# A feed-forward down projection turned by token, with split operands, and a convolution that reads PSUM

**Profiler page.** How to read it: one execution, slowest core, us unless ns; L and a number is a source line. 1 busy time by engine, 2 the same in 40 slices (tenths; PEclk the granted TensorE clock), 3 DMA queues, 4 the chain that set the end, 5 groups by cost and what they waited for, 6 DMA issues and landing times.

```text
span 375.5 us, 6868 instructions; the slowest of 8 cores (373.2 to 375.5 us)
## 1 busy us (share of the span) xinstructions
PE 367.2 (98%) x2860; PEld 341.6 (91%) x2860; DVE 210.1 (56%) x473; ACT 127.5 (34%) x234; POOL 35.8 (10%) x68
## 2 busy tenths in 40 slices
PE   7999999999999999999999999999999999999993
PEld 7888888888799999989999999999999999999993
DVE  1896539930234688888888534263775555520003
ACT  3870131120214446566555620313443232330001
POOL 4333021000060000000000000013000000000000
PEclk9999999999999999999999999999999999999997
DMA  7999621291095997777857588996889886669801
GB/s 176 302 307 313 152 53 33 79 300 70 4 321 141 263 335 232 225 75 202 208 197 226 138 260 318 295 288 209 290 292 300 281 296 223 247 215 288 284 0 56
DMA packets 11870, 79.76 MB, mean 212 GB/s; under 512 B 2640, under 2 KB 3792, under 8 KB 7360
## 3 DMA queue, kind: packets, MB, share of 16 engines
q1 hardware_dynamic: 7632, 74.73, 62.5%
q10 hardware_dynamic: 3440, 2.58, 3.2%
q0 software_dynamic: 768, 2.02, 2.2%
HBM read 78.09 MB, written 1.24 MB: 211 GB/s over the span
## 4 chain that ended last, share of the span: by engine, by line
PE 96%; DMA 2%; DVE 1%; ACT 0%; issue 0%
PE ps L1074 26%; PE ps L1294 20%; PE ps L1000 12%; PE ps L1055 12%; PE ps L1310 10%; PE ps L1262 4%; PE ps L1140 3%; PE ps L1171 3%; PE ps L1161 2%; DMA x_raw<-x_keys 2%; PE ps L1268 1%; PE ps L1062 0%; PE ps L1212 0%; DVE y_t L976 0%; DVE sub L905 0%; PE ps L1041 0%
## 5 line engine op out<-in xcount | busy, mean ns | idle before, releaser
L1074 PE MATMUL ps<-h,ring 128*128 128x131 f32 (+2 forms) x640 | 79.6, 278 | 0.0
L1074 PEld LDWEIGHTS ps<-h,ring 128*128 128x128 f32 x640 | 75.2, 189 | 2.9 <-issue 2.3
L1294 PE MATMUL ps<-h,ring 128*128 128x131 f32 x672 | 75.9, 275 | 0.0
L1294 PEld LDWEIGHTS ps<-h,ring 128*128 128x128 f32 x672 | 75.8, 190 | 0.0
L1310 PE MATMUL ps<-g_t,ring 128*128 128x129 f32 x352 | 39.5, 274 | 0.0
L1310 PEld LDWEIGHTS ps<-g_t,ring 128*128 128x128 f32 x352 | 39.4, 191 | 0.0
L961 DVE SCALAR_TENSOR_TENSOR conv<-up_x,conv_p,conv 128x131 f32<-128x131 f32 x88 | 27.4, 353 | 13.8 <-ACT conv L609 13.0
L609 ACT ACTIVATE conv<-up_x,conv_p 128x131 f32<-128x131 f32 x44 | 19.5, 489 | 44.3 <-DVE up_x L951 44.3
L1055 PE MATMUL ps<-w_lo,x_hi 128*128 128x512 f32 x64 | 25.3, 396 | 0.0
L1055 PE MATMUL ps<-w_hi,x_hi 128*128 128x512 f32 x64 | 25.3, 395 | 0.0
L1055 PE MATMUL ps<-w_hi,x_lo 128*128 128x512 f32 x64 | 25.3, 395 | 0.0
(11 more groups left out here) (214 smaller groups left out, 534.4 us busy)
## 6 DMA issues: line engine op xcount, KB each, us to landing
ring<-w_in SPq DMA_DIRECT2D x11, 2048.0 KB, 13.8
ring<-w_up SPq DMA_DIRECT2D x11, 2048.0 KB, 10.8
ring<-w_dn SPq DMA_DIRECT2D x8, 1408.0 KB, 8.2
ring<-w_br SPq DMA_DIRECT2D x3, 2048.0 KB, 12.1
ring<-w_out SPq DMA_DIRECT2D x2, 2048.0 KB, 10.7
x_raw<-x_keys SPq DMA_DIRECT2D x7, 513.5 KB, 7.7
ring<-w_key SPq DMA_DIRECT2D x8, 256.0 KB, 8.1
x_str<-x_keys ACTq DMA_DIRECT2D x1, 524.0 KB, 6.3
```

Source lines behind the costliest of these rows:

```text
L1074: t = M(out, w[:, k, ct * P:(ct + 1) * P], x[:, k, cols], start=(k == 0), stop=(k == count - 1))
L1294: t = M(tiles(UP_BANKS[n % 4], 2, NQ)[:, i, :], panel(p, KT)[:, k, (2 * (n % 2) + i) * P:(2 * (n % 2) + i + 1) * P], h2[:, k, :], start=(k ...
```

**Starting point.**

| | us |
|---|---|
| median of 3 runs | 376.97 (376.45 to 377.38) |
| profiled execution, span of the slowest core | 375.5 |
| spans of the 8 cores in it | 373.2 to 375.5 |

**Reference program.**

```python
def conv_ffn(h, prefix, w_up, conv_w, conv_b, w_down):
    up = h @ w_up                                  # 1024 -> 2 * 2816
    T = up.shape[1]
    ext = jnp.concatenate([prefix.astype(up.dtype), up], axis=1)
    c = conv_b + sum(ext[:, j:j + T] * conv_w[j] for j in range(CONV_WIDTH))   # 3 taps
    gate, val = jnp.split(c, 2, axis=-1)
    return (jax.nn.gelu(gate) * val) @ w_down, ext[:, -(CONV_WIDTH - 1):]

def layer(...):
    ...
    x = x + rms_norm(mixed, g_mix_post)
    f, conv_state = conv_ffn(rms_norm(x, g_ffn_pre), conv_prefix, w_up, conv_w, conv_b, w_down)
    x = x + rms_norm(f, g_ffn_post)
    return x, pool_state, k, vv, v, conv_state
```

**Modification.** The down stage is computed by token: the gated activations are the stationary operand, 512 output features are the moving columns, and two banks hold the two halves of 128 tokens by 1024 features, summed over 22 groups of rows. Eighteen groups are computed as three products of split operands (`g_hi`, `g_lo`, `down_hi`, `down_lo`); groups 12, 15, 18 and 21 are computed in fp32 unsplit. ScalarE makes the high parts, VectorE `g_lo`, and GpSimd alone the low parts of w_down, one instruction of 128x1024 for each of the 18 groups. The high parts of the first eight groups are made during the up stage. GpSimd's program has `conv_out`'s store, with a wait for the last of the 22 copies into `tails`, right behind the low part of group 0. The sample token's down product moves to VectorE, 22 multiply-adds of 128x1024 in PSUM; a low part of w_down also waits for the sample's multiply-add of the same group. From the seventh pair on, ScalarE and VectorE read the up tiles in PSUM, and the row scale is in `h2n` instead; a bank is free once its convolution is done. The residual is turned by 8 transposes on TensorE after the fifth pair. The squares of a token are summed by ScalarE as it squares each half, and the output is stored by token in two halves. The first panel of w_down has a buffer of its own and is loaded during the up stage.

```diff
+DN_ROWS = PANEL // D
+DN_PANELS = -(-FT // DN_ROWS)
+NPANEL = W_DN + DN_PANELS - 1
+
+
+DN_PLAIN = (12, 15, 18, 21)
+DN_SPLIT = tuple(f for f in range(FT) if f not in DN_PLAIN)
+DN_LAST = 3
+NHI = 11
+UP_EARLY = 6
+
+EARLY_HI = {12: (0,), 13: (1,), 14: (2,), 15: (3,), 18: (4,), 19: (5,), 20: (6,), 21: (7,)}
+EARLY_SUM = {12: (0,), 13: (1,), 14: (2,), 15: (3,), 18: (4,), 19: (5,), 20: (6,), 21: (7,)}
+FIRST_DN_AT = W_UP + 6
+TURN_AT = 4
...
-            pool.wait_ge(tail_made, 1)
-            pool.dma_start(conv_out, tails[:, :, :]).then_inc(conv_stored, 16)
-            for d in range(1, KT - 1):
-                square_sum(sub_sq[:, d:d + 1, HALO:], 4 + KT + d + 1, 2 + KT - 1 + d)
+
+            def low_weights(f):
+
+                pool.wait_ge(dhi_made, DN_SPLIT.index(f) + 1)
+                pool.wait_ge(smp_made, f + 1)
+                G.tensor_tensor(down_lo(f), down_weights(f), down_hi(f)[:, :].bitcast(F32), ALU.subtract).then_inc(dlo_pool, 1)
+
+            for f in DN_SPLIT:
+                low_weights(f)
+                if f == DN_SPLIT[0]:
+                    pool.wait_ge(tail_made, FT)
+                    pool.dma_start(conv_out, tails[:, :, :]).then_inc(kv_stored, 16)
...
+            def high_gated(n):
+
+                act.wait_ge(g_made, n + 1)
+                A(g_hi[:, n, :], g_t[:, n, 0:P], ACT.Copy).then_inc(ghi_made, 1)
+
+            def high_weights(f):
+
+                m = DN_SPLIT.index(f)
+                act.wait_ge(*down_in(f))
+                if m >= NHI:
+                    act.wait_ge(dn_ps, DN_SPLIT[m - NHI] + 1)
+                A(down_hi(f)[:, :], down_weights(f), ACT.Copy).then_inc(dhi_made, 1)
...
-                act.wait_ge(up_left, 2 * n + 2)
-                act.wait_ge(state_made, 1)
+                if n < UP_EARLY:
+                    act.wait_ge(up_left, n + 1)
+                else:
+                    act.wait_ge(up_ps, n + 1)
+                act.wait_ge(state_made, 4)
                 if n >= 2:
                     act.wait_ge(g_made, n - 1)
+                A(tails[:, 2 * n:2 * n + 2, 0:3], up_of(n)[:, :, P:NQ], ACT.Copy).then_inc(tail_made, 1)
                 for i in range(2):
                     t = 2 * n + i
-                    A(conv[n % 2][:, i, :], up_x[:, t, 2:UX], ACT.Identity, bias=conv_p[:, t, 3:4], scale=conv_p[:, t, 2:3]
+                    A(conv[n % 2][:, i, :], up_of(n)[:, i, HALO:NQ], ACT.Identity, bias=conv_p[:, t, 3:4], scale=conv_p[:, t, 2:3]
                       ).then_inc(conv_a, 1)
+                if n >= 2 and n - 2 in DN_SPLIT:
+                    high_gated(n - 2)
                 if n >= 1:
                     act.wait_ge(conv_2, 2 * n)
                     A(conv[(n - 1) % 2][:, 0, :], conv[(n - 1) % 2][:, 0, :], ACT.Gelu_apprx_tanh).then_inc(gelu_made, 1)
+                if n == TURN_AT + 1:
+                    act.wait_ge(x1t_ps, 1)
+                    for c in range(2):
+                        A(half(x1_tok, c), bank(TURN_BANKS[c]).rearrange("p (k n) -> p k n", n=P), ACT.Copy).then_inc(x1t_left, 1)
+                for f in EARLY_HI.get(n, ()):
+                    high_weights(f)
             act.wait_ge(conv_2, 2 * FT)
             A(conv[(FT - 1) % 2][:, 0, :], conv[(FT - 1) % 2][:, 0, :], ACT.Gelu_apprx_tanh).then_inc(gelu_made, 1)
+            for n in (FT - 2, FT - 1):
+                if n in DN_SPLIT:
+                    high_gated(n)
+            for f in DN_SPLIT:
+                if f not in [e for n in EARLY_HI for e in EARLY_HI[n]]:
+                    high_weights(f)
             act.preload_act_table_set("natural_log_exp_and_others")
-            A(tails[:, :, :], up_x[:, :, UX - TAIL:UX], ACT.Copy).then_inc(tail_made, 1)
-            for d in range(KT):
-                act.wait_ge(dn_ps, d + 1)
-                A(sub_sq[:, d, HALO:], bank(d % 4)[:, 0:P + 1], ACT.Square).then_inc(subsq_made, 1)
-            rstd(2)
+            act.wait_ge(smp_made, FT)
+            A(smp_sbuf, smp_sum().rearrange("p b (k n) -> p (b k) n", n=P), ACT.Copy).then_inc(smp_made, 1)
+            act.wait_ge(smp_ps, 1)
+            A(sq_smp[:, :], bank(4)[:, 0:KT], ACT.Square, accum_out=sum_smp[:, :]).then_inc(subsq_made, 1)
+            act.wait_ge(ss_ps, 3)
+            A(rs_smp[:, :], bank(5)[:, 0:1], ACT.Ln, bias=eps[:, :], scale=1.0 / D).then_inc(rln_made, 1)
+            act.wait_ge(rln_made, 3)
+            A(rs_smp[:, :], rs_smp[:, :], ACT.Exp, scale=-0.5).then_inc(rstd_made, 1)
+            for c in range(2):
+                act.wait_ge(dn_half, c + 1)
+                act.wait_ge(subsq_made, 4 + KT + 1 + c)
+                A(sq_tok[:, :], bank(DN_BANKS[c]), ACT.Square, accum_out=sum_tok[:, c:c + 1]).then_inc(subsq_made, 1)
+            act.wait_ge(subsq_made, 4 + KT + 3)
+            act.wait_ge(scaled, 5)
+            A(rs_out[:, 1:2], sum_tok[:, 1:2], ACT.Ln, bias=rs_out[:, 0:1], scale=1.0 / D).then_inc(rln_made, 1)
+            act.wait_ge(rln_made, 4)
+            A(rs_out[:, 1:2], rs_out[:, 1:2], ACT.Exp, scale=-0.5).then_inc(rstd_made, 1)
...
+            def sample_down(f):
+
+                x1 = g_t[:, f, P:P + 1]
+                w = down_weights(f).rearrange("p (b n) -> p b n", b=2)
+                dve.wait_ge(*down_in(f))
+                dve.wait_ge(g_made, f + 1)
+                if f == 0:
+                    t = V.tensor_scalar(smp_sum(), w, x1, None, ALU.mult)
+                else:
+                    dve.wait_ge(smp_made, f)
+                    t = V.scalar_tensor_tensor(smp_sum(), w, x1, smp_sum(), ALU.mult, ALU.add)
+                t.then_inc(smp_made, 1)
+
             def gated(n):
 
                 dve.wait_ge(gelu_made, n + 1)
-                gate, value = conv[n % 2][:, 0, :], conv[n % 2][:, 1, :]
-                V.tensor_tensor(g_t[:, n, P:], gate[:, NQ - 1:], value[:, NQ - 1:], ALU.mult)
-                V.tensor_tensor(g_t[:, n, 0:P], gate[:, 0:P], value[:, 0:P], ALU.mult).then_inc(g_made, 1)
+                V.tensor_tensor(g_t[:, n, :], conv[n % 2][:, 0, :], conv[n % 2][:, 1, :], ALU.mult).then_inc(g_made, 1)
+
+            def low_gated(n):
+
+                dve.wait_ge(ghi_made, DN_SPLIT.index(n) + 1)
+                V.tensor_tensor(g_lo[:, n, 0:P], g_t[:, n, 0:P], g_hi[:, n, :].bitcast(F32), ALU.subtract).then_inc(glo_made, 1)
 
             for n in range(FT):
-                dve.wait_ge(up_ps, n + 1)
-                src = tiles(UP_BANKS[n % 4], 2, NQ)
-                two = up_x[:, 2 * n:2 * n + 2, :]
-                if n == 0:
-
-                    dve.wait_ge(part_read, 2)
-                    for i, one in ((0, prod[0][:, 1, :]), (1, first_up(2))):
-                        V.tensor_tensor(up_x[:, i, 0:NA], one[:, 0:NA], rs_str[:, 0:NA], ALU.mult)
-                        V.tensor_tensor(up_x[:, i, UX - 1:UX], one[:, NA:NQ], rs_str[:, NA:NQ], ALU.mult).then_inc(up_left, 1)
-                else:
-                    V.tensor_tensor(two[:, :, 0:NA], src[:, :, 0:NA], rs_str[:, 0:NA].unsqueeze(1).to_broadcast([P, 2, NA]), ALU.mult
-                                    ).then_inc(up_left, 1)
-                    V.tensor_tensor(two[:, :, UX - 1:UX], src[:, :, NA:NQ], rs_str[:, NA:NQ].unsqueeze(1).to_broadcast([P, 2, 1]),
-                                    ALU.mult).then_inc(up_left, 1)
+                if n < UP_EARLY:
+                    dve.wait_ge(up_ps, n + 1)
+                    if n == 0:
+                        dve.wait_ge(part_read, 2)
+                        V.tensor_tensor(up_s[:, 0, 0, :], prod[0][:, 1, :], rs_str[:, :], ALU.mult)
+                        V.tensor_tensor(up_s[:, 0, 1, :], first_up(2), rs_str[:, :], ALU.mult).then_inc(up_left, 1)
+                        V.tensor_tensor(h2n[:, :, :], h2[:, :, :], rs_str[:, :].unsqueeze(1).to_broadcast([P, KT, NQ]), ALU.mult
+                                        ).then_inc(h2_made, 1)
+                    else:
+                        V.tensor_tensor(up_s[:, n, :, :], tiles(UP_BANKS[n % 4], 2, NQ), rs_str[:, :].unsqueeze(1).to_broadcast([P, 2, NQ]),
+                                        ALU.mult).then_inc(up_left, 1)
+                dve.wait_ge(conv_a, 2 * n + 2)
                 for tap, made in ((1, conv_1), (0, conv_2)):
                     for i in range(2):
                         t = 2 * n + i
-                        if tap:
-                            dve.wait_ge(conv_a, t + 1)
-                        else:
+                        if tap == 0:
                             dve.wait_ge(conv_1, t + 1)
-                        c = conv[n % 2][:, i, :]
-                        V.scalar_tensor_tensor(c, up_x[:, t, tap:tap + NQ], conv_p[:, t, tap:tap + 1], c, ALU.mult, ALU.add
+                        c = conv[n % 2][:, i, 0:P]
+                        V.scalar_tensor_tensor(c, up_of(n)[:, i, tap:tap + P], conv_p[:, t, tap:tap + 1], c, ALU.mult, ALU.add
                                                ).then_inc(made, 1)
+                    if tap:
```

(195 more changed lines are left out.)

46 lines of the change are left out of this document (28 added, 18 removed).

**Forecast.** It took TensorE to bound the up stage and GpSimd's low parts the down stage. Down stage +2.0, transposes +1.3, end -1.4, about +1.9 us on 376.97 us, gave 378.8 us, range 374.0 to 384.0 us.

**After the run.** Change in run time: +2.8%.

The kernel takes 387.45 us (median of 5 runs, 387.08 to 388.61) against 376.97 us before; the ratio is 1.0285 with a 95% interval of 1.0269 to 1.0302. It became slower by 10.5 us, 2.85%. The profiled execution took 387.08 us, its slowest core spans 385.3 us.

What follows compares the result with a forecast made beforehand.

Steps and rivals of the forecast that it cites:

- TensorE bounds both stages before, and the up stage after: Up and down stages: TensorE busy without a gap before; up stage stays TensorE-bound, as VectorE's work fits a pair's time.
- TensorE alone would need 32 us for the down stage, with 0.23 us for a split product: Down stage on TensorE: 18 split groups of six products take 25 us, four fp32 groups 7 us, together 32 us.
- The store holds 17 low parts back, and they pace the stage: GpSimd's order: the store waits for the last up pair, holding 17 low parts; stage 40 to 43 us against 39.3 us.
- A low part takes 2.0 to 2.2 us, so 17 take 34 to 37 us: GpSimd, down stage: 1024 elements estimated from smaller instructions at 2.0 to 2.2 us, seventeen at 34 to 37 us.
- GpSimd starts 0.9 us after the up stage: Start of the down stage: 0.9 us for GpSimd's wait and the store's issue before the held-back low parts.
- Nothing interrupts GpSimd's run: Down stage: the 17 low parts were counted at 34 to 37 us, with no term for a gap between them.
- About 5 us of TensorE's work stay behind the last low part: End of down stage: rest of the first half, sample's sums and second half's last three groups, about 5 us on TensorE.
- The end shrinks from 4.4 to 3.0 us: Last product to last addition: a square of 512 columns, a gain, two tiny functions, two additions; 3.0 us, -1.4 us.
- Transposes 1.3 us: The added transposes were to lengthen the kernel by about 1.3 us.
- The strongest way to the other side: Rival case: GpSimd needs only 1.7 us a low part, stage 35 us, time 372.5 us; chance of faster 0.26.

**Why the prediction missed: GpSimd did set the pace, but its instruction cost more and two waits were left out.**

The change made the kernel slower by 10.5 us (387.45 against 376.97 us, ratio 1.0285, interval 1.0269 to 1.0302), because the down stage went from 39.3 to 50.1 us and was paced by GpSimd. GpSimd made 17 of the 18 low parts of w_down in it, at 2.36 us each; a low part is what an fp32 block of 128x1024 weights leaves when its high part is subtracted. In one run GpSimd made only the first 512 columns of each low part and TensorE used them for both halves of the output, so that TensorE's work stayed and the second half lacked its own low part: this kernel took 375.6 us. With only the store of the convolution state moved behind the last low part, so that five low parts in place of one were begun in the up stage, the span of cores 0 to 3 fell from 384.4 to 376.3 us.

The prediction gave 378.8 us (374.0 to 384.0 us) and slower as the likeliest direction. Point by point:

1. *TensorE bounds both stages before, and the up stage after.* Right. On the same core the up stage ended at 328.0 us before and at 328.6 us after.
2. *TensorE alone would need 32 us for the down stage, with 0.23 us for a split product.* Right: products follow after 0.23 us, and with GpSimd's cost halved and the store moved the stage took 33.2 us without a gap, of which 1.7 us are the sample's sums.
3. *The store holds 17 low parts back, and they pace the stage.* Right, and it is the main cause. GpSimd idled 28.0 us in front of the store.
4. *A low part takes 2.0 to 2.2 us, so 17 take 34 to 37 us.* This is the term that was mis-sized most: 2.36 us each, 40.05 us. The two rows with two inputs, 0.70 us for 262 elements and 0.47 us for 131, have 1.7 ns between them for an element, and carried on to 1024 they give 2.0 us. Between 512 elements (1.25 us, in the halved run) and 1024 an element costs (2.36 - 1.25) / 512 = 2.2 ns. Why the small instructions cost less for an element is open; they also differ in kind, as they add in place and write fp32, while the low parts write fp32r. The cost hardly depends on the engines beside it: with GpSimd made to wait until VectorE was through with its operations on two SBUF operands, a low part took 2.34 us. The Trainium skill, GPSIMD Engine Reference, section 3.1, has about 2.6 cycles per element for two inputs in fp32 and counts with 1.2 GHz; by estimate from it 1024 elements take 2.2 us plus the dispatch. The traces agree with it (2.2 ns for an element).
5. *GpSimd starts 0.9 us after the up stage.* It started after 2.8 us. ScalarE waited 4.8 us for the high part of group 4, whose panel was issued at 307.3 us and landed at 324.2 us, and the sample's multiply-add of the same group waited on VectorE for the same panel. Both engines were still behind when the up stage ended: ScalarE made a high part until 329.6 us, and then the last copy into `tails` waited 0.67 us for VectorE's gated tile and began at 330.3 us. The prediction looked at GpSimd's wait but not at what the engine that ends it had to do first. This point was read from the trace and not tried in a run of its own.
6. *Nothing interrupts GpSimd's run.* There was a gap of 2.1 us. While GpSimd ran six low parts back to back, VectorE's addition of 2 columns, with both operands in SBUF, took 13.4 us. The sample's multiply-add of group 7 stood behind it, and GpSimd's seventh low part waits for that one. With GpSimd made to wait until VectorE was through, the block and the gap were gone and the span of cores 0 to 3 was not shorter (385.15 against 384.4 us), so the block cost about its gap.
7. *About 5 us of TensorE's work stay behind the last low part.* Right, 5.2 us.
8. *The end shrinks from 4.4 to 3.0 us.* It took 4.1 us. ScalarE's order has the sample's reciprocal root, 0.4 us, in front of both squares, so the square of the first half, which could have been made earlier, came behind the last product too. The chain is this root, one square with the reading of its sum (0.7 us), both gains (1.26 us) and both additions (1.41 us); the prediction had one gain and no root of the sample.
9. *Transposes 1.3 us.* They took 0.9 us.

The down stage adds up: 2.8 + 40.05 + 2.1 + 5.2 = 50.1 us, where the prediction had 0.9 + 34 to 37 + 5 = 40 to 43 us. Of the nearly 9 us between the middle of that and 50.1 us, 4.5 are the instruction's cost, 2.1 the gap, 1.9 the late start. The misses outside the stage nearly cancel: 1.1 us more at the end, 0.7 us less in the up stage with its transposes. The strongest way to the other side was a low part of 1.7 us, that is, an error of the same term in the wrong direction. The range was too narrow for what it hung on: a term that is taken 17 times and extrapolated to four times the largest two-input row.

A second limit would have limited a cure. With seven groups in plain fp32 in place of four GpSimd was done 5.9 us earlier, but the span of cores 0 to 3 fell only by 1.7 us, as TensorE, held back through the first eight groups, then needed all the time that was left.

**What to carry to other kernels.**

A wait in an in-order engine's program holds back all that stands behind it, so read where a store stands, and then read in the order of the engine that ends the wait what stands in front there. When a stage is to become an even race between two engines, price the instruction that is repeated at its own size and number of inputs, and multiply its error by its count before giving a range. Where a large gain on the busiest engine fails to show, look for the engine whose idle time vanished.

**What the runs showed of the hardware.**

VectorE with two SBUF operands stands still while GpSimd subtracts two SBUF operands: 13.4 us for an addition of 2 columns that takes 0.15 us, 6.9 us when GpSimd's run was half as long, and 1.2 to 2.1 us where GpSimd's instructions of 1024 columns stood alone, as with the store moved; each time it ended with GpSimd's instruction. It did not get in between six back-to-back instructions. The Trainium skill, SBUF — State Buffer, section Who interferes with whom, says that a VectorE instruction with two SBUF inputs contends with a GpSimd instruction that reads SBUF. It has the shared ports as an exclusive lock, and issue order decides which engine waits. The traces agree for single instructions, and show that over a run without gaps the block can last for the whole run. VectorE's multiply-adds with one operand in PSUM were not slowed (1.28 us for 1024 columns with and without GpSimd), and GpSimd kept 2.34 to 2.40 us beside them. Once in each of several runs GpSimd was the later one: its low part that began while VectorE was in two subtractions with two SBUF operands took 2.67 us in place of 2.36 us, and with 512 columns 1.61 us in place of 1.25 us. That VectorE held it up is read from these times and not tried by itself.

After TensorE had stood idle for 3.1 to 3.6 us its products followed at 0.43 us in place of 0.23 us for a while, at a granted clock of 1.2 GHz. One such stretch after the idle time of 3.63 us (us, busy times, granted clock 0.50, DMA share):

```profile
334.20:336.40 2.20, 2.20 (x6) 1.70 (x6) 2.20 (x1) 0.00 (x0) 2.20 (x2) 0.50 1.00 357
```

In the run with halved low parts and the store in place the granted clock was 0.70 over 5.7 us, by estimate 1.7 us of TensorE's work (0.30 x 5.7).
